# Stick-breaking attention: the sum of later key blocks formed on VectorE, and one matmul with minus ones in place of two

**Profiler page.** One profiled execution on the slowest core, in us unless ns is written; L12 is line 12 of the kernel. 1 busy time (PEld: TensorE's weight loads), 2 busy tenths in 40 slices (PEclk: granted clock), 3 DMA queues, 4 the chain that ended last, 5 costly groups with the idle time before them and its releaser, 6 DMA issues.

```text
span 2447.8 us, 50486 instructions; the slowest of 8 cores (2434.7 to 2447.8 us)
## 1 busy us (share of the span) xinstructions
PE 2301.0 (94%) x17866; PEld 1588.4 (65%) x17866; DVE 660.9 (27%) x1296; ACT 817.3 (33%) x2207; POOL 538.5 (22%) x607
## 2 busy tenths in 40 slices
PE   4689999999999999999979999999999999999996
PEld 3565766657666676767644488887666666665665
DVE  3541111111112444444443410004322222210114
ACT  2326555465554434343451144442000000001111
POOL 1022333223332110201110011125333333310100
PEclk9899999999999999999989999999999999999998
DMA  8672646526465454746789346555665766548453
GB/s 169 170 137 40 95 62 87 73 40 95 59 90 69 59 86 62 96 71 89 100 126 216 112 78 75 70 64 73 94 78 70 95 82 83 69 91 159 60 79 147
DMA packets 308923, 224.64 MB, mean 92 GB/s; under 512 B 22864, under 2 KB 296656, under 8 KB 303056
## 3 DMA queue, kind: packets, MB, share of 16 engines
q0 software_dynamic: 266768, 142.67, 47.7%
q1 hardware_dynamic: 41344, 77.71, 10.2%
q10 hardware_dynamic: 576, 1.04, 0.2%
HBM read 327.28 MB, written 36.73 MB: 149 GB/s over the span
## 4 chain that ended last, share of the span: by engine, by line
PE 85%; ACT 4%; DMA 4%; issue 3%; DVE 2%; SPq 0%; DVEq 0%; POOL 0%; ACTq 0%; POOLq 0%
PE bank L1670 19%; PE bank L733 14%; PE bank L740 13%; PE bank L1606 10%; PE bank L1886 8%; PE bank L1391 5%; DMA arena<-w_out 2%; DMA arena<-xall 1%; PE bank L951 1%; PE bank L705 1%; PE bank L1026 1%; PE bank L1183 1%; PE bank L1033 1%; PE bank L1185 1%; PE bank L1109 1%
## 5 line engine op out<-in xcount | busy, mean ns | idle before, releaser
L1670 PE MATMUL bank<-arena 128*128 128x368 bf16 (+1 forms) x3072 | 477.6, 317 | 0.0
L740 PE MATMUL bank<-arena 128*128 128x256 bf16 (+3 forms) x3328 | 403.3, 276 | 27.3 <-DMA arena<-w_in 12.4
L1670 PEld LDWEIGHTS bank<-arena 128*128 128x128 bf16 x3072 | 297.9, 98 | 169.4 <-issue 0.2
L740 PEld LDWEIGHTS bank<-arena 128*128 128x128 bf16 (+1 forms) x3328 | 325.3, 100 | 89.7 <-issue 37.0
L733 PE MATMUL bank<-arena 128*128 128x368 bf16 (+2 forms) x2048 | 369.0, 334 | 0.2
L733 PEld LDWEIGHTS bank<-arena 128*128 128x128 bf16 x2048 | 198.1, 98 | 142.9 <-issue 5.6
L424 POOL DMA_DIRECT2D arena<-w_in x188 | 141.5, 771 | 579.4 <-PE bank L1606 301.6
L1886 PE MATMUL bank<-arena 128*128 128x384 bf16 (+3 forms) x1728 | 254.1, 310 | 4.7 <-DMA arena<-w_out 4.7
L1606 PE MATMUL bank<-arena 128*128 128x256 bf16 (+1 forms) x2304 | 256.8, 274 | 1.7 <-DVE arena L1436 1.7
L1606 PEld LDWEIGHTS bank<-arena 128*128 128x128 bf16 (+1 forms) x2304 | 227.1, 100 | 31.1 <-issue 7.3
L1886 PEld LDWEIGHTS bank<-arena 128*128 128x128 bf16 (+1 forms) x1728 | 159.1, 100 | 99.8 <-issue 10.5
(11 more groups left out here) (181 smaller groups left out, 2367.8 us busy)
## 6 DMA issues: line engine op xcount, KB each, us to landing
arena<-w_in POOLq DMA_DIRECT2D x320, 256.0 KB, 9.2
arena<-xall SPq DMA_DIRECT2D x24, 1024.0 KB, 6.5
arena<-w_out POOLq DMA_DIRECT2D x20, 768.0 KB, 18.7
arena<-csk POOLq DMA_DIRECT2D x16, 512.0 KB, 5.9
arena<-csv POOLq DMA_DIRECT2D x16, 512.0 KB, 8.7
arena<-cfk POOLq DMA_DIRECT2D x16, 512.0 KB, 6.3
arena<-cfv POOLq DMA_DIRECT2D x16, 512.0 KB, 7.9
arena<-w_out POOLq DMA_DIRECT2D x8, 1024.0 KB, 13.0
```

The costliest lines, as they stand in the source:

```text
L740: ins = pe.matmul(out=bk[0:rows, 0:264 if n == 1 else 256], lhsT=hT[:, c, t0:t0 + rows], rhs=w[:, c, :], start=(c == 0), stop=(c == 15))
L1670: ins = pe.matmul(out=o, lhsT=slab[:, k, wc], rhs=h1T[:, k, t0:t1], start=(k == 0), stop=(k == 15))
```

**Timings so far.**

| | before |
|---|---|
| time, median of 3 runs | 2450.79 us |
| the profiled execution's own time | 2449.35 us |
| its span, slowest core | 2447.8 us |
| TensorE (PE) busy, share of span | 2301.0 us, 94% |
| VectorE (DVE) busy | 660.9 us, 27% |
| ScalarE (ACT) busy | 817.3 us, 33% |
| GpSimd (POOL) busy | 538.5 us, 22% |
| suffix matmuls L1026, L1031, L1033, first to last start | 176.9 to 777.5 us |

**Computes.**

```python
def sb_core(q, k, v, qpos, kpos):
    z = jnp.einsum('bqhd,bkhd->bhqk', q, k).astype(jnp.float32) * ATTN_SCALE
    before = kpos[None, :] < qpos[:, None]
    log_stay = jnp.where(before, jax.nn.log_sigmoid(-z), 0.0)
    after = lax.cumsum(log_stay, axis=3, reverse=True) - log_stay
    a = jnp.where(before, jnp.exp(jax.nn.log_sigmoid(z) + after), 0.0)
    return jnp.einsum('bhqk,bkhd->bqhd', a.astype(v.dtype), v)
```

**Patch.** For every prompt pair but the first of a half, VectorE now forms, for each of the two blocks, the running sum plus the pair's other block times a 0/1 column (`evod`), and one matmul with minus ones adds that to the scores. The two matmuls on `Srun` and the two with the own-first and other-first matrices are gone; the first pair and the cached streams keep theirs. GpSimd also writes zeros into the 128 columns of `Srun` that the next pair begins with. The sums lie in the buffer of the forget row, so the first forget tile comes after the last `C`.

```diff
--- before.py
+++ after.py
@@ -148,6 +148,7 @@
     steps_ = STEPS[m_]
     lag_ = 2 if m_ else 1
     weight_ = [step_cols(st_) + 256 for st_ in steps_] + [256] * lag_
+    first_row_ = False
     todo_ = with_gates(PROJ if g_ < 7 else [])
     total_ = sum(proj_cols(t_[0], t_[2]) for t_ in todo_) * (1 if g_ < 7 else 2.5)
     ev_ = []
@@ -170,9 +171,12 @@
             if part_ == 0 and not m_ and s_ + 2 < NSTEP and steps_[s_ + 2][0] == "p" and steps_[s_ + 2][3] == 0:
                 ev_.append(new_tile("F", g_, steps_[s_ + 2][1], steps_[s_ + 2][2]))
             if part_ == 0 and s_ == NSTEP - 1 and g_ < 7 and GROUPS[g_ + 1][0] == 0:
-                ev_.append(new_tile("F", g_ + 1, 0, 512))
+                first_row_ = True
             if part_ == 0 and m_ and 1 <= s_ <= NSTEP:
                 ev_.append(("C", s_ - 1))
+            if first_row_:
+                ev_.append(new_tile("F", g_ + 1, 0, 512))
+                first_row_ = False
             if part_ == 1 and s_ >= lag_:
                 ev_.append(("V", s_ - lag_))
                 k_, hh_, b_, pp_ = steps_[s_ - lag_]
@@ -227,12 +231,16 @@
         if k_ == "p":
             PROMPT_NO[g_, s_] = pn_
             pn_ += 1
+LATER_NO = {}
+later_ = 0
 sum_, sum1_, last_ = 0, 0, None
 for g_ in range(NSB):
     for s_, (k_, hh_, b_, pp_) in enumerate(STEPS[1]):
         if k_ != "p":
             continue
         PRIOR[g_, s_] = last_
+        later_ += 2 * (pp_ < (7 if b_ else 3))
+        LATER_NO[g_, s_] = later_
         if pp_ > 0:
             sum_ += 1
             if pp_ < (7 if b_ else 3):
@@ -362,7 +370,8 @@
 
         gT = main.take([128, 48], F32)
         lngbT = main.take([128, 64], F32)
-        scratch = main.take([128, 16], F32)
+        scratch = main.take([128, 14], F32)
+        evod = view_at(main.top - 8, [128, 2], F32)
         slab_off = main.top
         slab_raw = [main.take([128, SLAB_BYTES // 2], BF16) for _ in range(NSLAB)]
         hT_off = main.top
@@ -392,9 +401,11 @@
         sums_off = rC.top
         spb = [[rC.take([128, 512], F16) for _ in range(2)] for _ in range(2)]
         Srun = [rC.take([128, 512], F16) for _ in range(2)]
+        Frow0 = rC.take([128, 512], F32)
+        later = [Frow0.bitcast(F16)[:, 512 * z:512 * z + 512] for z in range(2)]
         recip = view_at(sums_off, [128, 512], F32)
         quot = view_at(sums_off + 2048, [128, 512], F32)
-        Frow = [rC.take([128, 512], F32), view_at(sums_off + 4096, [128, 512], F32)]
+        Frow = [Frow0, view_at(sums_off + 4096, [128, 512], F32)]
 
 
         s_slab = [[sem(f"slab{i}_{q}_landed") for q in range(4)] for i in range(NSLAB)]
@@ -609,6 +620,8 @@
                     dve.tensor_tensor(out=csuf[:, t, :], in0=csuf[:, t + 1, :], in1=clfT[:, t + 1, :], op=ALU.add).then_inc(s_csuf, 1)
                 return
             dve.wait_ge(s_cst2, 16)
+            dve.tensor_copy(out=evod[:, 0:1], in_=cst_f[:, NBC + NHC + C_EV, 0:1])
+            dve.tensor_copy(out=evod[:, 1:2], in_=cst_f[:, NBC + NHC + C_OD, 0:1])
             dve.tensor_copy(out=ident_f, in_=cst_f[:, NBC + NHC + C_ID, :])
             dve.wait_ge(s_F, 1)
             dve.tensor_scalar(out=Fneg, in0=banks[7][:, 0:128].rearrange("p (a b) -> p a b", a=16), scalar1=-1.0,
@@ -670,6 +683,7 @@
         s_z = sem("sb_scores_made")
         s_e = sem("sb_exp_made")
         s_sp = sem("sb_softplus_made")
+        s_T = sem("sb_later_sums_made")
         s_S = sem("sb_running_sum_made")
         s_S1 = sem("sb_running_sum_begun")
         s_c = sem("sb_suffix_summed")
@@ -776,7 +790,9 @@
                                   ).then_inc(s_ed, 1)
             elif kind == "F":
                 k = fox_half(g, hh, i)
-                if k == 1:
+                if k == 0:
+                    dve.wait_ge(s_c, 2 * (NSTEP * NSB - 1))
+                elif k == 1:
                     dve.wait_ge(s_S, SUM_TOTAL)
                     dve.wait_ge(s_c, 2 * NSTEP * NSB)
                 elif k >= 2:
@@ -994,6 +1010,8 @@
                 pool.wait_ge(s_c, 2 * PRIOR[g, s] + 2)
             if SUM_NO[g, s] > 1:
                 pool.wait_ge(s_S, SUM_NO[g, s] - 1)
+            if lo:
+                pool.memset(new[:, lo - 128:lo], 0.0)
             if k == 0:
                 pool.tensor_tensor(out=new[:, lo:512], in0=spb[n % 2][0][:, lo:512], in1=spb[n % 2][1][:, lo:512], op=ALU.add
                                    ).then_inc(s_S, 1)
@@ -1025,13 +1043,30 @@
             for z in range(2):
                 pe.matmul(out=o[z][:, lo:512], lhsT=minus_SLI, rhs=sp_[z][:, lo:512], start=False, stop=False, skip_group_check=True)
             if pp < first:
-                lo1 = step_lo(base, pp + 1)
-                pe.wait_ge(s_S, SUM_NO[divmod(PRIOR[g, s], NSTEP)])
                 for z in range(2):
-                    pe.matmul(out=o[z][:, lo1:512], lhsT=minus_ones, rhs=Srun[(first - pp) % 2][:, lo1:512], start=False, stop=False, skip_group_check=True)
+                    pe.wait_ge(s_T, LATER_NO[g, s] - 1 + z)
+                    pe.matmul(out=o[z][:, lo:512], lhsT=minus_ones, rhs=later[z][:, lo:512], start=False, stop=True,
+                              skip_group_check=True).then_inc(s_c, 1)
+                return
             for z in range(2):
                 pe.matmul(out=o[z][:, lo:512], lhsT=minus_other_first(pp) if z else minus_own_first(pp), rhs=sp_[1 - z][:, lo:512],
                           start=False, stop=True, skip_group_check=True).then_inc(s_c, 1)
+
+        def dve_later_sb(dve, g, s):
+
+            kind, hh, base, pp = STEPS[1][s]
+            first = 7 if base else 3
+            if kind == "c" or pp == first:
+                return
+            n = NSTEP * g + s
+            lo = step_lo(base, pp)
+            dve.wait_ge(s_sp, 2 * n + 2)
+            dve.wait_ge(s_S, SUM_NO[divmod(PRIOR[g, s], NSTEP)])
+            dve.wait_ge(s_c, 2 * PRIOR[g, s] + 2)
+            for z in range(2):
+                c = (pp + z) % 2
+                dve.scalar_tensor_tensor(out=later[z][:, lo:512], in0=spb[n % 2][1 - z][:, lo:512], scalar=evod[:, c:c + 1],
+                                         in1=Srun[(first - pp) % 2][:, lo:512], op0=ALU.mult, op1=ALU.add).then_inc(s_T, 1)
 
         def act_weights_sb(act, g, s):
             kind, hh, base, pp = STEPS[1][s]
@@ -1285,6 +1320,8 @@
                     dve_forget(dve, x)
                 elif what == "Z" and not sb:
                     dve_scores_fox(dve, g, x)
+                elif what == "C":
+                    dve_later_sb(dve, g, x)
                 elif what == "V" and sb:
                     dve_values_sb(dve, g, x)
                 elif what == "V":
```

**Outcome.** Run time went up by 4.9%.

| | before | after |
|---|---|---|
| time, median | 2450.61 us | 2569.57 us |
| ratio | 1 | 1.0486, 95% interval 1.0454 to 1.0519 |
| span of the profiled execution | 2447.8 us | 2568.1 us |
| TensorE busy, share of span | 94% | 91% |
| first and last start of the suffix matmuls | 177.0, 777.5 us | 170.6, 896.5 us |

What follows compares the result with a forecast made beforehand. TensorE was taken to bound the stick-breaking stage. Step losses and gains summed to +67 us with 1x sums, or near +35 us with double-rate fp16 sums; between them 2505 us was forecast, range 2450 to 2550.

Steps and rivals of the forecast that it cites:

- The main cause: Suffix steps: last two matmuls wait for two VectorE sums, queued behind the tile copy; about 0.9 us lost per ordinary step.
- the loss per step: 80 suffix steps: 42 behind ordinary tiles +38 us, 16 behind gates +35, 22 free -6; +67 us with 1x sums.
- The free steps: 22 of the 80 suffix steps, with VectorE free, gain 0.25 us each, -6 us in all.
- The sums: VectorE's scalar_tensor_tensor in the suffix steps, estimated at 0.65 us per 512 columns.
- the hedge below it: If fp16 sums ran at double rate, steps behind a tile would lose only 0.3 us; total near +35 us.
- The gain: Removing two running-sum matmuls in 80 suffix steps returns at most about 24 us of TensorE time.
- The strongest way to the other side: Sums finish under tile and score matmuls, TensorE never waits, 24 us return: 2427 us; within 2% had chance 0.45.

**Why the prediction was too low, with the right direction.**

The prediction was 2505 us (2450 to 2550), slower by over 2% at 0.53; measured were 2569.57 us.

**The main cause, which the prediction named.** TensorE works in order and stops ahead of the last two matmuls of a suffix step until VectorE has made two sums; VectorE works in order too, and the sums stand in its queue behind the copy of the projection tile that TensorE has just finished, or behind a gate multiply that waits for ScalarE. In the changed kernel's trace TensorE waits 96.1 us for the sums in 137 places. The proof is that order alone repairs it: with the sums moved to the start of VectorE's step and ahead of gate multiplies, with the same arithmetic and the same matmuls, the kernel took 2437.99 us, 0.9950 of before, where the change as it was made took 1.0486. With equal sums that nobody read it took 0.9992: VectorE's work is not the cost, the wait is.

**The step that failed: the loss per step.** The prediction gave 42 steps behind an ordinary projection tile a loss of 0.9 us each and 16 steps behind a gate 2.2 us, and let 22 of the 80 steps go free of waits, with a gain of 0.25 us each: in sum +67 us. It went down to +55 in case the fp16 sums ran at double rate. Measured were +119. Added up from the timelines of core 7, whose records are complete in both traces, from the first suffix matmul of a step to the next work of TensorE, the 80 steps took 83.6 us before and 197.2 after, 114 more. Twelve steps behind a gate multiply (not 16) lost 2.4 us each, near the forecast; the other 68 lost 1.25 us each, and none was free. The terms that were off:

- The free steps: there were none. TensorE waited in all 80 steps, and VectorE sat idle only 0.6 us ahead of the 160 sums, so the sums nearly always followed another VectorE operation at once; the tile of the half step before delays them as well. With a loss of 1.25 us in place of a gain of 0.25, the 22 steps alone are worth 33 us.
- The sums: 744 ns per 512 columns, not the 650 guessed, and no double rate. In the profile of before, the same operation from PSUM took 746 ns, which would have been the right number; the hedge below it cost 12 us.
- The refill: a waited matmul does not overlap its predecessor. In a stream a 512-column matmul takes 0.215 us from start to start, alone 0.38 us, so each wait costs about 0.16 us beyond the idle that the trace counts, and there are two in a step. A tile behind a waited matmul also starts late, 0.33 us after it in the second piece below (680.37 to 680.70). Of the 197.2 us, 95.8 are idle and 59.4 is what the four matmuls of these steps took in the kernel without sums, where nothing held them up; the other 42 us were lost beyond the idle, a few of them to the low clock. The page of the Trainium skill titled "TensorE: Matmul & The Clock Gate" has the same pair in its sections on single matmul latency and the back-to-back gap (379 and 216 ns by its formulas for 512 columns); this trace agrees with both, and shows nothing of the 131 ns that the second section gives for a sustained stream.
- The clock, which the prediction left out altogether. The granted clock of the stage fell from 1.00 to 0.96, and the projection tiles, whose matmuls did not change, took 387.8 us instead of 368.9 on core 7: 19 us.

An account of the stage on core 7, from the first to the last start of its suffix matmuls, 600.5 us before and 721.4 after: 96 idle + 42 beyond the idle - 24 removed matmuls + 19 clock on the tiles - 10 at the values' matmuls (62.6 to 53.0 us), which wait less for ScalarE = 123 us, against the 121 by which it grew.

**The clock, seen in the rows.** The timeline of TensorE after, two pieces:

```profile
182.31 0.32 PE L1048 MATMUL bank<-arena 128*128 128x384 f16 x1 [2.11 <-DVE arena L1068]
182.84 0.32 PE L1048 MATMUL bank<-arena 128*128 128x384 f16 x1 [0.21 <-DVE arena L1068]
183.21 3.45 PE L754 MATMUL bank<-arena 128*128 128x256 bf16 x16
...
679.70 0.38 PE L1048 MATMUL bank<-arena 128*128 128x512 f16 x1 [0.90 <-DVE arena L1068]
680.37 0.38 PE L1048 MATMUL bank<-arena 128*128 128x512 f16 x1 [0.29 <-DVE arena L1068]
680.70 1.91 PE L754 MATMUL bank<-arena 128*128 128x256 bf16 x16
```

and the windows view of the same kernel around the two tiles (the clock is the third number from the end):

```profile
183.30:186.40 3.10, 3.10 (x16) 2.22 (x16) 0.00 (x0) 0.48 (x2) 2.06 (x2) 0.51 0.00 0
...
680.70:682.40 1.70, 1.70 (x17) 1.46 (x16) 0.00 (x0) 0.67 (x2) 0.00 (x0) 1.00 0.00 0
```

The same 16 matmuls take 1.91 us at the upper level (2.4 GHz) and 3.45 us at the lower (0.51, 1.2 GHz) right after TensorE had sat idle 2.11 and 0.21 us. It does not happen after each wait: behind idle spells of 0.90 and 0.29 us the second tile ran at the upper level. With the waits filled by 69 us of matmuls that do nothing, the mean granted clock of the stage was 1.00 and the kernel took 2552.52 us, 17 us less. The same page of the Trainium skill, in its section on a second failure mode of the clock, says that short idle spells between groups of matmuls make the clock swing between its two levels; these runs agree.

**The gain was sized right, its limit not.** About 24 us was given as the most that the removed matmuls could return. With four matmuls and no sums, which leaves the pair's other block out of the result, the kernel took 2435.4 us against 2451.3, 16 us less, although the 80 steps themselves became 24 us shorter; the rest became waits for ScalarE, 33.4 us against 26.4.

**The strongest way to the other side was real, and one reorder away.** The prediction's rival was that the sums finish under other work, since their inputs are made a step earlier, and 24 us come back. Their inputs were indeed early; in the order of the change VectorE could not use that. In the better order, with the sums at the start of VectorE's step and ahead of gate multiplies, 12 us came back.

**What to carry to other kernels.**

When work moves from a busy engine to an idle one, look at where it stands in the idle engine's queue, not at that engine's busy share: 27% busy did not keep each step from losing over a microsecond, because the sums stood behind work that only just became ready. Place such work where its inputs are first ready, ahead of anything that waits for the consumer's own last output or for a third engine. And price a wait of TensorE by more than its idle time: add the overlap lost at each restart, and look at the granted clock of the stage.

**What the runs showed of the hardware that was not expected.**

A VectorE sum of two fp16 tensors with a per-partition factor, all in SBUF, runs no faster than the same operation on f32 from PSUM: 744 against 746 ns for 512 columns.

When such a sum overlaps GpSimd's fp16 add, both get slower. In the kernel with the sums moved to the start of VectorE's step and ahead of gate multiplies (2437.99 us), in the timeline:

```profile
187.04 1.66 POOL L1027 TENSOR_TENSOR arena<-arena 128x512 f16<-128x512 f16 x1 [4.18 <-PE bank L1056]
...
187.60 1.64 DVE L1076 SCALAR_TENSOR_TENSOR arena<-arena 128x512 f16<-128x512 f16 x1
...
188.84 1.42 POOL L1031 TENSOR_TENSOR arena<-arena 128x512 f16<-128x512 f16 x1
```

and in its groups by form:

```profile
L1076 DVE SCALAR_TENSOR_TENSOR arena<-arena 128x512 f16<-128x512 f16 x96 | 93.1, 1010 | 12.5 <-ACT arena L1004 9.8 <-PE bank L1056 1.9
```

One sum of 512 columns took 1.64 us and the add beside it 1.66 us. Where the sums held TensorE up, and GpSimd in turn waited for TensorE, the two did not meet, and the sums took 744 ns; before, the adds took 1148 ns. The mean sum went to 1010 ns here, and it cost little, since TensorE waited only 3.9 us for all of them. The rows would fit the two engines taking turns (the first add ends at 188.70, just under its usual 1.15 us after the second sum starts at 187.60), but what they share was not tried.
